# One key page per step instead of two per turn in the decode stream of a hybrid decoder step

## The edit

The stream goes by steps of one key page instead of turns of two: transposes of page s, scores of page s-1, value page s-11, and in every second step a chunk at the end. ScalarE, GpSimd and SyncE follow the same steps. The lag from a key page to its value page is 11 steps (it was five turns, ten pages). There are 33 chunks in the stream, as before: three of them in the first eight steps, then four in each eight, and two after the last key page (three before).

```diff
--- before.py
+++ after.py
@@ -846,9 +846,9 @@
         N_FILL = N_FP + KT
         N_U, N_GP, N_PL, N_PB, N_AB, N_UP = N_FILL, N_FILL + KT, 3 * KT, 4 * KT, 5 * KT, 6 * KT
         NC = len(CHUNKS)
-        V_LAG = 5
-        TURNS = NB * NPG // 2 + V_LAG
-        places = [k for k in range(1, TURNS - 2) if k != NB * NPG // 2 - 1]
+        V_LAG = 11
+        STEPS = NB * NPG + V_LAG
+        places = [1, 3, 5] + [b * NPG + j for b in range(1, NB) for j in (0, 2, 4, 6)] + [NB * NPG, NB * NPG + 2]
         CHUNK_AT = {place: TT + i for i, place in enumerate(places)}
         assert TT + len(places) == NC * N_FILL
 
@@ -984,36 +984,32 @@
             else:
                 ins.then_inc(os_full, 1)
 
-        def pages_at(turn):
-
-
-            keys = [divmod(2 * turn + i, NPG) for i in range(2)] if turn < NB * NPG // 2 else None
-            values = [divmod(2 * (turn - V_LAG) + i, NPG) for i in range(2)] if turn >= V_LAG else []
-            return keys, values
+        def pages_at(step):
+
+
+            keys = divmod(step, NPG) if step < NB * NPG else None
+            scores = divmod(step - 1, NPG) if 1 <= step <= NB * NPG else None
+            values = divmod(step - V_LAG, NPG) if step >= V_LAG else None
+            return keys, scores, values
 
         def pe_phase2(e):
 
-            for turn in range(TURNS):
-                keys, values = pages_at(turn)
+            for step in range(STEPS):
+                keys, scores, values = pages_at(step)
                 if keys:
-                    pe_key_page(e, *keys[0])
-                if values and values[0][1] == 0:
-                    pe_probs(e, values[0][0])
-                if keys:
-                    if turn in CHUNK_AT:
-                        pe_chunk(e, CHUNK_AT[turn], {})
-                    pe_key_page(e, *keys[1])
-                    pe_page_scores(e, *keys[0])
-                    if keys[1][1] == NPG - 1:
-                        pe_new_scores(e, keys[1][0])
-                for b, j in values:
-                    pe_value_page(e, b, j)
-                    if j == NPG - 1:
-                        pe_value_page(e, b, NPG)
-                if keys:
-                    pe_page_scores(e, *keys[1])
-                elif turn in CHUNK_AT:
-                    pe_chunk(e, CHUNK_AT[turn], {})
+                    pe_key_page(e, *keys)
+                if scores:
+                    pe_page_scores(e, *scores)
+                if values:
+                    pe_value_page(e, *values)
+                    if values[1] == NPG - 1:
+                        pe_value_page(e, values[0], NPG)
+                if keys and keys[1] == NPG - 1:
+                    pe_new_scores(e, keys[0])
+                if NPG <= step < STEPS - 1 and step % NPG == V_LAG % NPG - 1:
+                    pe_probs(e, (step - NPG) // NPG)
+                if step in CHUNK_AT:
+                    pe_chunk(e, CHUNK_AT[step], {})
 
         def act_store(e, b, par, h):
 
@@ -1044,24 +1040,21 @@
 
         def act_phase2(e):
             e.wait_ge(o_st, NH * 16 + 1)
-            for turn in range(TURNS):
-                keys, values = pages_at(turn)
+            for step in range(STEPS):
+                keys, scores, values = pages_at(step)
                 if keys:
-                    act_key_page(e, *keys[0])
-                if turn and turn % (NPG // 2) == 0 and turn // (NPG // 2) <= NB:
-                    act_sample_exp(e, turn // (NPG // 2) - 1)
-                if keys:
-                    act_key_page(e, *keys[1])
-                if values and values[0][0] >= 1:
-                    b, j = values[0]
-                    if j == 0:
-                        e.wait_ge(os_copied, b + 1)
-                    for h in range(j, j + 2):
-                        act_store(e, b - 1, (b - 1) % 2, h)
-                if values and values[1][1] == NPG - 1:
-                    act_take_values(e, values[1][0])
-                if turn in CHUNK_AT:
-                    act_chunk(e, CHUNK_AT[turn])
+                    act_key_page(e, *keys)
+                if scores and scores[1] == NPG - 1:
+                    act_sample_exp(e, scores[0])
+                if values and values[1] == NPG - 1:
+                    act_take_values(e, values[0])
+                if values and values[0] >= 1 and values[1] < 4:
+                    if values[1] == 0:
+                        e.wait_ge(os_copied, values[0] + 1)
+                    for h in range(2 * values[1], 2 * values[1] + 2):
+                        act_store(e, values[0] - 1, (values[0] - 1) % 2, h)
+                if step in CHUNK_AT:
+                    act_chunk(e, CHUNK_AT[step])
             act_spill(e, N_FILL - 1)
             e.wait_ge(os_copied, NB + 1)
             for h in range(NH):
@@ -1129,12 +1122,12 @@
                 pool_queries(e, step, b)
             for p in range(TT):
                 pool_chunk(e, p)
-            for turn in range(TURNS):
-                b = turn // (NPG // 2)
-                if turn % (NPG // 2) == 0 and 2 <= b + 1 < NB:
+            for s in range(STEPS):
+                b, j = divmod(s, NPG)
+                if j == 1 and 2 <= b + 1 < NB:
                     pool_queries(e, step, b + 1)
-                if turn in CHUNK_AT:
-                    pool_chunk(e, CHUNK_AT[turn])
+                if s in CHUNK_AT:
+                    pool_chunk(e, CHUNK_AT[s])
 
         def sp_load_page(e, g, ring, sems, cache):
 
@@ -1174,21 +1167,16 @@
             for g in range(RV):
                 sp_load_values(e, g)
             sp_load_new_values(e)
-            for turn in range(TURNS):
-                keys, values = pages_at(turn)
-                if keys and 2 * turn + RK < NB * NPG:
-                    sp_load_keys(e, 2 * turn + RK)
-                if turn in CHUNK_AT:
-                    sp_chunk(e, CHUNK_AT[turn])
-                if keys and 2 * turn + RK < NB * NPG:
-                    sp_load_keys(e, 2 * turn + 1 + RK)
-                if turn == NB * NPG // 2 - 1:
-                    sp_prefetch_phase3(e, 0)
-                for b, j in values:
-                    if b * NPG + j + RV < NB * NPG:
-                        sp_load_values(e, b * NPG + j + RV)
-                if turn in (NB * NPG // 2, NB * NPG // 2 + 1):
-                    sp_prefetch_phase3(e, turn + 1 - NB * NPG // 2)
+            for step in range(STEPS):
+                if step + RK < NB * NPG:
+                    sp_load_keys(e, step + RK)
+                if 0 <= step - (NB * NPG - 2) < 3:
+                    sp_prefetch_phase3(e, step - (NB * NPG - 2))
+                if step >= V_LAG and step - V_LAG + RV < NB * NPG:
+                    sp_load_values(e, step - V_LAG + RV)
+                if step in CHUNK_AT:
+                    sp_chunk(e, CHUNK_AT[step])
+
 
 
 
```

## What the kernel has to compute

```python
h = rms_norm(x, norm_mix)
q, k, v, u, ga, gp = jnp.split(h @ w_in, SPLITS, axis=-1)
...
def sample_attention(q, k_new, v_new, lam, k_cache, v_cache, page_table, layer):
    k_past = k_cache[layer, page_table].reshape(b, -1, N_HEADS, 2, HEAD_DIM)
    v_past = v_cache[layer, page_table].reshape(b, -1, N_HEADS, V_DIM)
    s_past = jnp.einsum('bqhcd,bkhcd->bhcqk', q, k_past, preferred_element_type=jnp.float32)
    s_new = jnp.einsum('bqhcd,bkhcd->bhcqk', q, k_new, preferred_element_type=jnp.float32)
    s_new = jnp.where(jnp.tril(jnp.ones((t, t), dtype=bool)), s_new, NEG)
    s = jnp.concatenate([s_past, s_new], axis=-1) * scale
    p = diff_probs(s, lam).astype(v_new.dtype)     # softmax 1 - lam * softmax 2
    return (jnp.einsum('bhqk,bkhe->bqhe', p[..., :n_past], v_past)
            + jnp.einsum('bhqk,bkhe->bqhe', p[..., n_past:], v_new))
...
merged = sigmoid(ga) * (o @ w_attn_branch) + sigmoid(gp) * (pool_o @ w_pool_branch)
```

## The kernel as it stood

| | |
|---|---|
| time before | 2181.49 us median of 3 runs (2180.23 to 2182.05) |
| profiled execution | 2181.49 us, span 2179.7 us, mean granted clock 0.995 |
| busy over the span | PE 96%, PEld 88%, DVE 49%, ACT 31%, POOL 23% |
| TensorE's waits, 550 to 960 us | ktp copies 3.8 us (2 times, longest 3.4); k_pg loads 3.6 us (once); PTs 1.5; fw_lo 1.3 (once, after the stream); pts 0.7 (once, at the stream's end) |
| ScalarE, mean of one | ktp copy L1030 596 ns; chunk evacuation L888 about 474 ns; weight split fw_hi L1313 1062 ns |
| chunk matmuls L873 | about 0.17 us from one start to the next at full clock |

### Profiler output for the unedited kernel

One profiled execution on the slowest core, in us unless ns is written; L12 is line 12 of the kernel. 1 busy time (PEld: TensorE's weight loads), 2 busy tenths in 40 slices (PEclk: granted clock), 3 DMA queues, 4 the chain that ended last, 5 costly groups with the idle time before them and its releaser, 6 DMA issues.

```text
span 2179.7 us, 34549 instructions
## 1 busy us (share of the span) xinstructions
PE 2099.7 (96%) x13557; PEld 1915.5 (88%) x13557; DVE 1064.9 (49%) x1379; ACT 672.2 (31%) x1320; POOL 504.9 (23%) x382
## 2 busy tenths in 40 slices
PE   6999999999989999999999999999999999999998
PEld 6888888888879898899999977999999899999996
DVE  5665575665511011256673342455555555555555
ACT  4444444444434444223212221312221221122120
POOL 5433232332201011233232100212211221122120
PEclk9999999999999999999999999999999999999999
DMA  5121112211258888411123330101111111111112
GB/s 153 52 60 40 50 35 56 60 35 55 60 189 278 287 303 266 140 43 55 60 83 119 110 112 1 59 30 49 60 39 31 50 59 31 40 49 59 30 39 93
DMA packets 174428, 186.28 MB, mean 85 GB/s; under 512 B 8111, under 2 KB 147131, under 8 KB 174274
## 3 DMA queue, kind: packets, MB, share of 16 engines
q1 hardware_dynamic: 163786, 175.21, 25.8%
q10 hardware_dynamic: 10496, 8.92, 1.2%
HBM read 161.09 MB, written 23.24 MB: 85 GB/s over the span
## 4 chain that ended last, share of the span: by engine, by line
PE 57%; issue 28%; POOL 8%; DVE 2%; DMA 2%; ACT 1%; SPq 0%; POOLq 0%; ACTq 0%; DVEq 0%
PE PS L1330 14%; PE PS L873 8%; POOL fw_lo L1317 5%; PE PS L268 4%; PE PS L270 4%; PE PS L269 4%; PE PS L1807 4%; PE PS L302 3%; PE PS L1985 3%; PE PS L326 3%; PE PS L925 3%; POOL wd_lo L2158 2%; PE PS L315 2%; PE PS L979 1%; PE PS L940 1%
## 5 line engine op out<-in xcount | busy, mean ns | idle before, releaser
L1317 POOL TENSOR_TENSOR fw_lo<-fw_raw,fw_hi 128x1024 fp32r<-128x1024 f32 x86 | 214.5, 2495 | 862.1 <-ACT fw_hi L1313 840.4
L1330 PE MATMUL PS<-m_hi,fw_hi 128*128 128x384 f32 (+1 forms) x1032 | 228.6, 329 | 2.2 <-issue 2.1
L1330 PE MATMUL PS<-m_hi,fw_lo 128*128 128x384 f32 (+1 forms) x1032 | 227.5, 328 | 0.0
L1330 PE MATMUL PS<-m_lo,fw_hi 128*128 128x384 f32 (+1 forms) x1032 | 227.4, 328 | 0.0
L268 PE MATMUL PS<-w_hi,act_hi 128*128 128x384 f32 (+1 forms) x576 | 208.4, 362 | 0.0
L2112 DVE TENSOR_TENSOR x<-x,PS 128x512 f32<-128x512 f32 x198 | 136.0, 688 | 139.3 <-PE PS L1985 139.2
L270 PE MATMUL PS<-w_hi,act_lo 128*128 128x384 f32 (+1 forms) x576 | 195.9, 340 | 0.0
L269 PE MATMUL PS<-w_lo,act_hi 128*128 128x384 f32 (+1 forms) x576 | 195.3, 339 | 0.0
L1330 PEld LDWEIGHTS PS<-m_hi,fw_hi 128*128 128x128 f32 x1032 | 175.8, 188 | 3.5 <-issue 3.0
L1330 PEld LDWEIGHTS PS<-m_hi,fw_lo 128*128 128x128 f32 x1032 | 176.2, 188 | 0.1
L1330 PEld LDWEIGHTS PS<-m_lo,fw_hi 128*128 128x128 f32 x1032 | 176.2, 188 | 0.0
(11 more groups left out here) (254 smaller groups left out, 4083.5 us busy)
## 6 DMA issues: line engine op xcount, KB each, us to landing
k_pg<-in_cache_k_dram SPq DMA_DIRECT2D x64, 512.0 KB, 5.0
v_pg<-in_cache_v_dram SPq DMA_DIRECT2D x64, 512.0 KB, 5.5
fw_raw<-in_w_up_dram SPq DMA_DIRECT2D x44, 512.0 KB, 4.1
fw_raw<-in_w_in_dram SPq DMA_DIRECT2D x24, 512.0 KB, 4.3
wd_raw<-in_w_down_dram SPq DMA_DIRECT2D x22, 512.0 KB, 4.1
w_raw<-in_w_in_dram SPq DMA_DIRECT2D x21, 512.0 KB, 5.2
out_dram<-raw SPq DMA_DIRECT2D x16, 512.0 KB, 3.7
ga_scratch<-ga_ring ACTq DMA_DIRECT2D x8, 544.0 KB, 6.4
```

The lines of the kernel that those rows point to most:

```text
L1317: e.tensor_tensor(fw_lo[slot][:, 0:kts, :], fw_raw[:, 0:kts, :], fw_hi[slot][:, 0:kts, :].bitcast(F32), ALU.subtract).then_inc(fw_tail, 1)
L1330: ins = e.matmul(PS[:, 3 * slot + c, 0:cw], w[slot][:, kt, :], x[:, kt, c0:c0 + cw], start=first and kt == 0, stop=last and kt == KT - 1)
```

## Expected

TensorE, busy 210.00 of 210.00 us from 650 to 860 us, was taken to set the decode stream's time. Terms of -6, +7, +3 and +4 us summed to +7 to +8 us: 2189 us, range 2180 to 2197.

## Measured

The edit cost 0.58% of the run time.

| | before | after |
|---|---|---|
| median | 2181.77 us (4 runs) | 2194.55 us (4 runs, 2193.65 to 2196.14) |
| ratio | | 1.0058, 95% interval 1.0041 to 1.0076 |
| profiled execution | 2181.49 us, span 2179.7 us | 2194.61 us, span 2192.8 us |
| first key page to first matmul of the next phase | 288.47 us | 302.37 us |

The account below looks back on a forecast made before the run.

Parts of the forecast that it names:

- start: no wait for the fifth key page: Start of stream: two chunks instead of one ahead of that page remove TensorE's 3.60 us wait and half clock: -6 us.
- passages between full and narrow tiles: Throughout the stream: two round trips per page pair instead of one, 0.11 us per switch, 0.22 us a pair, 32 pairs: +7 us.
- ScalarE's copies late after a weight split: At ten chunks: evacuation and weight split precede the next page's copies, so TensorE waits some 0.3 us each: +3 us.
- end: last value pages waited for, low clock: Last eight value pages back to back: 3.6 us wait, up to 2.5 us lost to clock, about 2 us back: +4 us.
- The way named for the other side: Switches and copies hide under TensorE's pipelining, end waits only 2 us, start's gain remains: 2177 us; chance of faster 0.14.

## Looking back

### Why the direction of the prediction was right and its sum too small

The change made the kernel 12.8 us slower (2181.77 to 2194.55 us); 2189 us was forecast, within 2180 to 2197. The stream of cache pages became 13.9 us longer, in four parts:

| part | forecast | measured |
|---|---|---|
| start: no wait for the fifth key page | -6 us | -4.5 us between the two profiles |
| passages between full and narrow tiles | +7 us | 9.1 us by a run, 9.7 us as what remains beside the other three |
| ScalarE's copies late after a weight split | +3 us | +2.1 us by a run |
| end: last value pages waited for, low clock | +4 us | +7.3 us by a run; 0.7 us came back in the stream, 0.6 us behind it |

**The main cause is twofold: single pages double the passages of TensorE between full tiles and narrow ones (about 9 us), and the last eight value pages run with nothing between them, so that the last three are waited for (about 7 us in the traces).** The second was shown by moving two chunks from the middle to between the last value pages: the waits of 4.3 us went, the clock stayed at its upper level, and the stream was 7.3 us shorter in the profiled execution; the median time fell by 3.4 us only (2194.55 to 2191.17 us), so the cause is shown, and its size rests on single executions. The first was shown on the old kernel by moving one value page in each of 27 turns behind the chunk, with all other engines' programs unchanged: 6.2 us slower by the times and 6.9 us by the trace, 0.255 us for each passage and back, with no wait in those turns. And with both the chunks moved and ScalarE's copies put ahead of its other work, the kernel took 2187.70 us, and the work from the third chunk to the next phase still 9.1 us more than in the kernel before.

1. *A chunk more ahead of the fifth key page takes away a wait of 3.60 us and the half clock after it.* Right in mechanism: with only one chunk ahead of that page a wait of 3.75 us and the half clock came back, and the same work took 5.1 us more. The term was too large by 1.5 us between the two profiled executions: the half clock after an earlier wait of 3.45 us lasted into the first chunk, which took 5.70 instead of 4.25 us. Whether the order or the execution did this is open: that chunk begins 2.9 us after the wait in the new order and 4.4 us in the old one, and in the four profiles of the new order it took 5.70, 5.70, 5.56 and 4.31 us. The term also took the wait to be of one size; in another execution with the old order at the start (the one with the moved value pages) it was 1.75 us with no half clock after it, and against that one the gain is 1.2 us.

2. *0.11 us per switch, two more switches per pair of pages.* Right in kind, and too small. The forecast compared only what followed the value pages, 0.86 and 0.98 us (which is 0.12 us, not 0.11), and took the way back from full to narrow tiles at the same price without a row for it. The rows show that way: a key page takes 0.96 us ahead of scores and 0.85 us ahead of a chunk, and behind a value page it takes 1.02 us. Each pair takes 4.00 us of page work, not 3.69: 0.31 us instead of 0.22. Nothing of this shows as idle time, as TensorE was busy without a gap in these rows before and after; only the starts of the pieces show it. The Trainium skill's page "TensorEngine Tiling (Array Packing)", section "Key Properties", says that changing the tiling mode drains TensorE. By that rule the price should come with the change between full and narrow tiles, and not between two narrow ones; the trace agrees: from a value page to scores or to the next value page 0.43 us, to full tiles 0.55 us. That the time goes into a drain, no run here shows.

3. *ScalarE's evacuation and weight split stand ahead of the next copies.* Right: nine waits of 0.17 to 0.44 us from 640 to 880 us, 2.1 us in all. When the copies were put first, none was left there, and the stream was 2.1 us shorter against 3 forecast (the median time 3.5 us); one wait of 0.60 us ahead of them stayed, at 0.68 us.

4. *The last three value pages are fetched only as the first of their batch are used.* Right in mechanism, and too small. The end took 7.4 us more: the waits were 4.3 us (3.6 estimated), and 3.1 us more, most of it from the lower clock, were lost up to the next phase; the lower clock cost another 0.7 us in that phase's first tile (12.84 instead of 12.10 us), where at most 2.5 us had been counted. Of the 2 us that were to come back, the wait of 0.7 us at the last batch went, and the wait of 1.3 us for weights was swallowed, but the slow first tile took half of that again: behind the stream, up to the second tile, 0.6 us came back (13.84 us instead of 14.44). Net the end cost 6.1 us (7.4 less 0.7 and 0.6), where 4 us were forecast.

The errors of parts one, two and four have the same sign, and make up the 5.5 us between forecast and time together with the 0.9 us that the third was too large and what the executions vary by. The way named for the other side, with switches and copies hidden by pipelining and an end of 2 us, did not occur in any of its three conditions. The four parts add up to the stream's 13.9 us by construction, since the 9.7 us are what remains; independent of that are the 9.1 us above, and the price from the old kernel, 0.255 us for each of some 32 more passages, which gives 8.2 us, or 0.31 us by the rows, 9.9 us.

### What to carry to other kernels

An engine that is busy all the time can still lose time to the order of its work: group pieces that use the same tile form, and price a piece by the start of what follows it in each surrounding, not by idle time. When work is spread between transfers, look at the last round separately: what is fetched only when a buffer is released needs other work behind that release, and two chunks moved there made the stream 7.3 us shorter in the trace and the median time 3.4 us. A wait of some microseconds can also cost what runs at the lower clock after it, here most of 3.1 us on top of 4.3. One execution of each kernel is not enough to price a wait: the one at the start was 3.60 us in one execution and 1.75 us in another, after the same program.

### What the runs showed of the hardware that was not expected

The passage from narrow back to full tiles has a second part: the key page behind a value page took 1.02 us against 0.96 us behind a chunk, in addition to the 0.12 us that the value page itself was longer. And the time at the lower clock after a like wait differed between executions: after 3.44 and 3.45 us of wait, the first chunk, with the same program ahead of it, took 4.31 us in one and 5.70 us in another.
